# A thirteenth buffer in the ring of expert rows of a PEER stage

**Profile.** How to read it: one execution, slowest core, us unless ns; L and a number is a source line. 1 busy time by engine, 2 the same in 40 slices (tenths; PEclk the granted TensorE clock), 3 DMA queues, 4 the chain that set the end, 5 groups by cost and what they waited for, 6 DMA issues and landing times. The chain is left out here.

```text
span 924.2 us, 13756 instructions; the slowest of 8 cores (906.9 to 924.2 us)
## 1 busy us (share of the span) xinstructions
PE 800.3 (87%) x5183; PEld 569.0 (62%) x5183; DVE 585.9 (63%) x1281; ACT 280.3 (30%) x582; POOL 320.1 (35%) x317
## 2 busy tenths in 40 slices
PE   9999999999969988999899989877786767577686
PEld 7889999999968777888745963332232223223232
DVE  6637778789756776877633937655647474744345
ACT  5534444522337622322211233211112121210112
POOL 7624233210000076777300425433243424333330
PEclk9899999999989999999999878777698879887979
DMA  8115223332396743534056879999999999999995
GB/s 245 40 37 131 48 59 70 77 76 92 67 308 205 232 96 119 175 110 158 25 184 226 289 263 335 347 332 342 336 343 336 339 342 334 345 334 347 337 341 197
DMA packets 69401, 199.20 MB, mean 216 GB/s; under 512 B 32805, under 2 KB 39477, under 8 KB 53080
## 3 DMA queue, kind: packets, MB, share of 16 engines
q0 software_dynamic: 18736, 134.23, 42.4%
q1 hardware_dynamic: 41768, 61.87, 23.3%
q10 hardware_dynamic: 8832, 2.23, 1.3%
HBM read 192.75 MB, written 5.55 MB: 215 GB/s over the span
## 5 line engine op out<-in xcount | busy, mean ns | idle before, releaser
L1842 PE MATMUL peer_mx<-kT,peer_diag 128*128 128x512 f32 x168 | 95.7, 723 | 31.5 <-ACT peer_diag L1938 31.1
L1842 PE MATMUL peer_mx<-vT,peer_diag 128*128 128x512 f32 x168 | 93.8, 709 | 29.7 <-ACT peer_diag L1938 29.7
L1842 PEld LDWEIGHTS peer_mx<-kT,peer_diag 128*128 128x128 f32 x168 | 37.7, 231 | 88.1 <-issue 45.8
L1842 PEld LDWEIGHTS peer_mx<-vT,peer_diag 128*128 128x128 f32 x168 | 37.3, 228 | 84.1 <-issue 44.8
L2026 DVE SCALAR_TENSOR_TENSOR vT<-vT,h_own 128x1024 f32<-128x1024 f32 x42 | 51.0, 1224 | 50.6 <-DMA vT<-in_peer_uv,peer_idx 50.6
L1931 ACT ACTIVATE peer_gelu<-peer_hid 128x4 f32<-128x4 f32 (+2 forms) x36 | 7.4, 205 | 245.4 <-DVE vT L2026 87.5
L2026 DVE SCALAR_TENSOR_TENSOR kT<-kT,h_own 128x1024 f32<-128x1024 f32 x42 | 51.0, 1224 | 46.2 <-DMA kT<-in_peer_uv,peer_idx 46.1
L1733 POOL DMA_INDIRECT vT<-in_peer_uv,peer_idx x42 | 47.7, 1135 | 88.2 <-PE peer_mx L1842 72.7
L1842 PE MATMUL peer_mx<-w_out_late,peer_diag 128*128 128x512 f32 x88 | 52.6, 754 | 26.8 <-ACT peer_diag L1938 26.8
L668 PE MATMUL kv_m<-hT_hi,wh 128*128 128x272 f32 (+1 forms) x336 | 74.6, 326 | 0.0
L668 PE MATMUL kv_m<-hT_hi,wl 128*128 128x272 f32 (+1 forms) x336 | 73.0, 322 | 0.0
(11 more groups left out here) (452 smaller groups left out, 1645.7 us busy)
## 6 DMA issues: line engine op xcount, KB each, us to landing
own_wg<-in_w_gates SPq DMA_DIRECT2D x24, 512.0 KB, 8.7
w_kv<-in_w_kv SPq DMA_DIRECT2D x15, 512.0 KB, 3.9
kT<-in_x SPq DMA_DIRECT2D x8, 512.0 KB, 9.9
vT<-in_w_branches SPq DMA_DIRECT2D x8, 512.0 KB, 5.2
w_query<-in_w_query SPq DMA_DIRECT2D x4, 1024.0 KB, 12.4
w_own<-in_w_own SPq DMA_DIRECT2D x7, 512.0 KB, 5.5
a_skewed<-room ACTq DMA_DIRECT2D x8, 272.0 KB, 4.4
delta_blocks<-a_skewed SPq DMA_DIRECT2D x34, 64.0 KB, 3.0
```

The lines of the kernel that those rows point to most:

```text
L1842: return nc.tensor.matmul(ACC[:, c, :], DIAG[s % DIAGS][:], ROWS[s % RING][:, D + c * 512:D + (c + 1) * 512], start=False, stop=s == SLOTS ...
```

**Timings so far.**

| | before |
|---|---|
| median of 3 runs | 923.95 us (922.46 to 924.07) |
| the profiled execution's own time | 926.02 us |
| its span on the slowest core (core 4) | 924.2 us |
| spans of the 8 cores | 906.9 to 924.2 us |
| TensorE busy, share of the span | 87% |
| VectorE busy | 63% |
| ScalarE / GpSimd busy | 30% / 35% |
| gathers' queue (q0): bytes, packets | 134.23 MB, 18736 |
| read from HBM | 192.75 MB |

**Task.**

```python
def _peer(h, wq, sub_k1, sub_k2, u_tab, v_tab):
    q = (h @ wq).reshape(n_tok, PEER_HEADS, PEER_QUERY_DIM)
    s1, s2 = q[..., :half] . sub_k1, q[..., half:] . sub_k2     # per head
    v1, i1 = top_k(s1, 16);  v2, i2 = top_k(s2, 16)
    score, ci = top_k(v1[..., :, None] + v2[..., None, :], 16)
    idx = i1[ci // 16] * N_KEYS + i2[ci % 16]
    gate = softmax(score)
    u = take(u_tab, idx)
    hid = einsum('thkd,td->thk', u, h)
    act = gelu(hid) * gate
    vv = take(v_tab, idx)
    return einsum('thk,thkd->td', act, vv)
```

**Modification.** The list of buffers that are the stage's own gets a fifth entry: a tensor of its own, 128 partitions x 2,048 floats, with nothing to wait for. The ring's length is the length of the list, so it goes from 12 to 13. The new buffer is fifth in the list; those behind it serve the slot one later than before on the first round, and with the same waits. Slot s is gathered into buffer s mod 13 when `v_used` has reached s - 12.

```diff
         own_rows = [(WO[1][:, 2 * r:2 * r + 2].rearrange("p b c -> p (b c)"), 0) for r in range(2)]
-        own_rows += [(gates[:], 0), (norm1.rearrange("p i c -> p (i c)"), 0)]
+        own_rows += [(gates[:], 0), (norm1.rearrange("p i c -> p (i c)"), 0), (ph.sb("row", [P, 2 * D])[:], 0)]
 
         shared = [(k["rows"][r], 0 if i < 4 else 2 * (i - 4) + 10) for i, r in enumerate((6, 7, 2, 3, 0, 1, 4, 5))]
         ROWS = [r for r, _ in own_rows + shared]
         after_query = [q for _, q in own_rows + shared]
         RING = len(ROWS)
```

**Estimate beforehand.** The prediction took the kernel to be bound by the transfers of expert rows, with one hole before the first release. One gather of 3.13 us fits into it: 923.95 - 3.1 = 920.8 us, range 919.2 to 923.4 us.

**Effect.** New time over old: 0.9968, so close to no change.

The kernel with thirteen buffers takes 919.89 us (median of 9 executions, 917.96 to 922.43), the one with twelve 922.92 us (9 executions, 920.64 to 924.07): 3.0 us less. The ratio is 0.9968, 95% interval [0.9955, 0.9981].

A forecast was written before the change was run, and what follows sets the result against it.

The forecast's parts named there:

- The forecast of 3.1 us less: End of the kernel: 115 gathers left after the first release instead of 116, last row one gather earlier, 923.95 to 920.8 us.
- the hole, not the depth: Expert-row transfers: one more gather queued before 542 us fills part of the only hole; deeper prefetch later buys nothing, queue 99% busy.
- The hole is on the path: From the first release on, the queue is saturated, so one gather fewer moves the last row, matmuls and norm 3.1 us earlier.
- One gather's worth: From the thirteenth gather's issue to the last landing: 116 gathers in 362.8 us, so 3.13 us each.
- The release doesn't move: First buffer release, at 550.24 us: hangs on scores, dot products and matmuls whose data landed long before, so it stays.
- The unused time of 5.6 us: Between 540 and 560 us: a DMA share of 0.72 leaves 5.6 us unused, of which the extra gather takes 3.13 us.
- The dot products: Ahead of the first release at 550.24 us: named with scores and matmuls as work that the release hangs on.
- A row misread: Stretches from 520 to 540 us and from 560 us: DMA 99% busy, TensorE and VectorE said to have idle time.
- The danger it named: Gathers after the release: dearer transfers, 3.18 us in place of 3.13, cost 5.8 us, giving 926.6 us; chance of slower 0.06.
- The new place in memory: The new buffer's location, one of two possible reasons for each transfer being slightly dearer, 3.18 us in place of 3.13.

**Why the prediction was right, and where its picture was rough.**

**The main cause.** The transfers of expert rows are the bound from the first gather to the end, and there is one hole in them, ahead of the first release of a buffer. The thirteenth buffer lets one more gather be queued ahead of it. A buffer is released when its row has been weighed and may take the next gather. As the mean of eight cores the queued gathers last 36.2 us with twelve and 39.2 us with thirteen. Between two cores with the same release, 42 us behind the first gather, the unused DMA time about the release fell from 5.6 us to 3.0 us, and the time from the release to the last matmul of the experts from 366.6 to 363.1 us; as the mean of eight cores that time fell from 365.8 to 363.6 us. The kernel went from 922.92 to 919.89 us, 3.0 us less. The forecast of 3.1 us less was right in this; its 920.8 us was counted from 923.95 us, the median of three executions, which with nine is 922.92.

**It is the hole, not the depth.** The prediction said that the gather ahead of the hole is the whole gain and that a deeper ring buys nothing later. With the release delayed by some 7 us by copies on ScalarE, so that the hole was wide, and cores of equal release compared, the time from release to last matmul was 365.3 us with twelve buffers, 362.8 with thirteen, 366.0 with thirteen and the thirteenth gather held back until the release, and 362.3 with the new buffer used once and twelve from there on. (As means over the cores with a granted clock above 0.92: 365.8, 363.4, 365.2 and 363.1 us.) Without the delay, on a chip where the hole with twelve buffers was only 1.2 us in the mean, the cores took 919.3 us with twelve and 919.5 us with the new buffer used once: hardly a hole, and no gain to be seen. In the kernel with thirteen buffers, as in the one before, little was left for depth to fill: the DMA share from 580 to 880 us was 0.99 before and 1.00 after, on the slowest cores.

**The hole is on the path.** The prediction took it that DMA time lost there is lost at the end. With twelve buffers and the delay the cores took 919.7 us against 914.0 us without it, in the mean of those with a granted clock above 0.92. The Trainium skill, in "Perfetto Trace Analysis", section "Optimization Strategy", says that a gap which keeps coming back on the engine that should be saturated can mean too little room for the next tile, as by the count of buffers. The trace agrees that buffers were short, and adds a case: here the gap comes once, with a DMA share of 0.72 in one stretch of 20 us between stretches at 0.98 and 0.99.

**One gather's worth.** The prediction priced it at 3.13 us, from 362.8 us for 116 gathers. Measured: 3.0 us for the kernel, 3.5 us between two cores of equal release, 2.2 us as the mean over eight cores from first release to last packet (362.9 to 360.7 us); and going down to eleven buffers cost 2.2 us (standard error 0.4). With the delay, the mean spans fell by 1.5 us with thirteen buffers (standard error of the difference 0.4) and by 2.2 us with the new one used once, and the time from release to last matmul by 2.4 us in the mean. So the price holds for the hole, and what reaches the end is some 1.5 to 3.5 us by these measures. Of the 0.9 us missing from the 2.2, some 0.7 us is that a packet took 0.2% longer in the execution after. Why the spans under the delay gave less than a full gather isn't settled.

**The release doesn't move.** The prediction held that it hangs on work whose data are long there. That is so: it follows the query projections, not the ring. On cores of one chip that had 1.00 all through the projections, it came 36.75 us behind the first gather with twelve buffers in use, and 36.76 us with the new one in the first round. But it was pictured as one time, 42.1 us behind the first gather, and it isn't. With a granted clock of 0.81 a projection and its scores take 2.40 us, with 1.00 they take 2.01 us, and the releases of the cores before lay between 38.2 and 42.4 us, those after between 39.5 and 43.8 us. The unused time of 5.6 us, on which the prediction worked, is that of the slower cores; at a release of 38.2 us it was 1.8 us, less than a gather. The forecast came out because the slowest cores set the metric, and they had the wide hole; that this chip had one wider than a gather was luck, as another had not. The dot products, which it named as part of this path, were not on it: the first of them began 19 us behind the first gather, and the first GELU came only when ScalarE was through with the scores and the exponential, at 34.8 to 37.8 us before and 34.9 to 39.4 us after.

**A row misread.** The prediction gave TensorE idle time in every stretch that it looked at. From 520 to 540 us there is none: TensorE was busy for 20.00 of 20.00 us, with the very projections on which the release hangs. So ahead of the hole two things run at once, the transfers at a share of 0.98 and the projections without a pause, and the hole opens because the projections, with the 9.0 us of work behind them up to the release, end later than the queued transfers. The forecast didn't use the misreading.

**The danger it named.** It feared dearer transfers with one more gather in flight, 926.6 us. A packet of the gathers took 334.7 ns before and 335.3 ns after, in the mean of all cores: 0.2%, or at most 0.8 us of the 392 us that the packets take, and two single traces don't show that the change made it. With the delay it was the other way, 336.4 ns with twelve and 335.6 ns with thirteen. The new place in memory is out: with the buffer allocated and left unused the ratio to the kernel before was 0.9995 [0.9974, 1.0016].

**How fast the queue is.** At a DMA share of 0.99 to 1.00 the DMA engines of a core moved 339 GB/s before and 338 after. The Trainium skill, in "DMA: Bandwidth & Descriptors", section "Specifications", puts the share of the HBM that a core gets at about 358 GB/s. The trace lies 5% below that, with twelve buffers as with thirteen; on another chip, where a packet took 340 ns, it was 333 to 335 GB/s with eleven, twelve and thirteen.

**What to carry to other kernels.**

When a stage is bound by a saturated queue, as here, more buffers pay only at a hole, and each at most the lesser of the hole and a transfer's time. Look for the stretch where the DMA share drops, ask what ends it, and compare with the time that the queued transfers last; once the queue outlasts the wait, another buffer is worth nothing. To measure a few microseconds in such a stage, compare cores at an equal release time, from the release on, since the spans of single profiles also hold what differed ahead of it.

**What the runs showed that was not expected.**

- The same ring of twelve had a hole of 4.2 us in the mean of eight cores in the execution before, and of 1.2 us on another chip, with the new buffer allocated and left unused. There a packet of the gathers took 340 ns in place of 335, so the queue lasted 37.2 us in place of 36.2, and more cores had the projections at 1.00, so the release came at 38.4 us in place of 40.4. Both close the hole. So the worth of the change should depend on the chip; the changed kernel was not timed on that one.
- The granted clock wasn't the same on the cores of one execution. From 512 to 530 us of the kernel before, all four cores of die 0 had 1.00, the level of 2.4 GHz, and those of die 1 had 0.84, 0.84, 0.81 and 0.81, with TensorE busy for 18.00 of 18.00 us on core 0 as on core 4. The value 0.81 is neither of the two levels, 1.2 GHz (0.5) and 2.4 GHz (1.0). The Trainium skill, in "TensorE: Matmul & The Clock Gate", section "Seeing it yourself", knows it as a peak-current limit that sets a whole die to 13/16 of the clock, 1.95 GHz. The execution before agrees, die by die. The one after doesn't: cores 6 and 7 had 0.81 from 512 to 530 us of their own spans, and cores 4 and 5 of the same die had 1.00 there and at no time in their spans a stretch at 0.81. So here it took two cores of a die and left the other two.
- Delaying the first exponential by five copies on ScalarE moved the release to 45.2 us where it was 38.2 us with the last projection done at the same time, and cost the cores 5.7 us: ScalarE, 30% busy, is on the path for those microseconds. The copies took 5.3 of the 7.0 us; the rest was lost in the first matmuls with the diagonals, at a granted clock of 0.50 (1.2 GHz) behind 7.5 us without work for TensorE, where it was 1.00 without the delay.
